# A two-layer decoder step: the input norm's root moved from the rows to the products

### Which function is being tuned?

```
def rmsnorm(x, g):
    y = x * rsqrt(mean(x * x, axis=-1, keepdims=True) + EPS)
    return y * g

def in_proj(x, g1, w_in, av_g, qn_g, kn_g):
    z = rmsnorm(x, g1) @ w_in                    # (tokens, 1024) @ (1024, 2560)
    a = gelu(z[..., :1024]);  u = a[..., :512];  va = rmsnorm(a[..., 512:], av_g)
    q = z[..., 1024:1536];  k = z[..., 1536:2048];  vb = z[..., 2048:]
    return u, va, rmsnorm(q, qn_g), rmsnorm(k, kn_g), vb
```

### Which lines change?

`hn` is no longer written with scaled rows: TensorE turns x itself, and the root is applied to the products. ScalarE takes it as a per-partition scale in emptying the banks of k, v, q and va. For the gate blocks u and us, where tokens lie along the free side, the roots must lie along it too: VectorE writes five diagonal matrices of roots (`diagonals`), TensorE multiplies them by a matrix of ones behind the k products (five small products), VectorE copies the result (`roots`), and in `scale_gates` it multiplies each of the banks of u by it into `tmp`, from which ScalarE takes the gelu. Both buffers lie in `hn`, so its memset is split and the second half moves to step 3 of attention. On SP the load of x tile 1 moves ahead of the second piece of weights. In layer 1 TensorE's idle products start at the landing of the last scatter, and there are nine of them instead of ten.

```diff
 rows = x[:, t, :]                       # in turn_half; was hn[:, t % 2, :] for stage "h1"
@@ SP
+                    if i == 1 and l == 0:
+                        x_load(1)
@@ TensorE
                 if l:
-                    pe.wait_ge(x_ready.sem, l * NT + 1)
-                    keep_busy(10)
+                    Count.layer = l - 1
+                    pe.wait_ge(*y_out[(NSLOT - 1) % 2].at("y", "m", NSLOT - 1))
+                    Count.layer = l
+                    keep_busy(9)
+                def turn_input(t):
+                    if l == 0:
+                        pe.wait_ge(*dve_s.at("blank"))
+                        pe.wait_ge(x_in[t].sem, 16)
+                    turn_rows("h1", t, (x_ready.sem, l * NT + (t + 1)))
...
                 rows("k", 0)
+                pe.wait_ge(*dve_s.at("diagonals"))
+                for t in range(NT):
+                    u, n = ("T0", P) if t < TP else ("T1", NROW)
+                    if t in (0, TP):
+                        claim(u)
+                    mm(bank(u)[:, t % TP * P:t % TP * P + n], ones, diagonals[:, t * P:t * P + n], inc=...)
                 rows("v", 1)
@@ ScalarE
-                        nc.scalar.copy(dst[:, t, :], bank(u)).then_inc(*read[u].inc("z", name, t))
+                        nc.scalar.mul(dst[:, t, :], bank(u), stat["rs"][:, t:t + 1]).then_inc(*read[u].inc("z", name, t))
...
-                        nc.scalar.activation(catT[:, j, 0:TP * P], bank("F"), ACT.Gelu_apprx_tanh).then_inc(*read["F"].inc(name, j))
+                        act.wait_ge(*read["F"].at(name, j))
+                        nc.scalar.activation(catT[:, j, 0:TP * P], tmp[:, :], ACT.Gelu_apprx_tanh).then_inc(*act_s.inc(name, j))
@@ VectorE
                         if t == NT - 1:
                             sums("k", 0)
-                        scaled(t)
                         turned(t)
                     sums("k", 1)
                     constants()
+                vec.memset(ones, 1.0)
+                for t in range(NT):
+                    dve.wait_ge(*pool_c.at("rs1", t))
+                    ins = vec.tensor_scalar(diagonals[:, t * P:(t + 1) * P], ident, stat["rs"][:, t:t + 1], None, ALU.mult)
+                ins.then_inc(*dve_s.inc("diagonals"))
...
+                def scale_gates(name, j):
+                    dve.wait_ge(*full["F"].at(name, j))
...
+                        out, src, by = tmp[:, :], bank("F"), roots[:, 0:TP * P]
+                    before = {("u", 1): ("u", 0), ("u", 2): ("u", 1), ("u", 3): ("u", 2), ("us", 0): ("u", 3)}.get((name, j))
+                    if before:
+                        dve.wait_ge(*act_s.at(*before))
+                    vec.tensor_tensor(out, src, by, ALU.mult).then_inc(*read["F"].inc(name, j))
```

More of the change, by code:

```diff
@@ L262, in program @@
                   v[:, 0:TP, :].rearrange("p t n -> p (t n)"), kva[:, 0:TP, :].rearrange("p t n -> p (t n)")]
+        diagonals = hn[:, 0, 0:NT * P]
+        roots, ones = hn[:, 1, 0:TOK], hn[:, 1, TOK:TOK + P]
         rows_of = sb("rows_of", [P, NT, E, 4], BF16)
@@ L690, in turn_half @@
             def turn_half(stage, t, hf):
-                rows = x[:, t, :] if stage == "x" else hn[:, t % 2, :]
+                rows = x[:, t, :]
                 u = f"T{hf}"
@@ L765, in _ @@
                 rows("k", 0)
+                pe.wait_ge(*dve_s.at("diagonals"))
[3 more added lines that the diff above has]
+                        claim(u)
+                    mm(bank(u)[:, t % TP * P:t % TP * P + n], ones, diagonals[:, t * P:t * P + n], inc=full[u].inc("roots") if t >= TP - 1 else None)
                 rows("v", 1)
@@ L1164, in square_heads @@
                         act.wait_ge(*dve_s.at("ssk", NT - 1))
-                    nc.scalar.activation(sqj[at, t % 2, :], bank(u)[at, :], ACT.Square).then_inc(*act_s.inc("sq", name, t))
+                    nc.scalar.activation(sqj[at, t % 2, :], bank(u)[at, :], ACT.Square, scale=stat["rs"][at, t:t + 1]).then_inc(*act_s.inc("sq", name, t))
                 def evacuate(name, dst):
@@ L1185, in _ @@
                 square_heads("q", TP, "S0", LOW)
-                nc.scalar.copy(qz[LOW, TP, :], bank("S0")[LOW, :])
-                nc.scalar.activation(kva[HIGH, TP, :], bank("S0")[HIGH, :], ACT.Gelu_apprx_tanh).then_inc(*read["S0"].inc("z", "qva"))
+                nc.scalar.mul(qz[LOW, TP, :], bank("S0")[LOW, :], stat["rs"][LOW, TP:TP + 1])
+                nc.scalar.activation(kva[HIGH, TP, :], bank("S0")[HIGH, :], ACT.Gelu_apprx_tanh, scale=stat["rs"][HIGH, TP:TP + 1]).then_inc(*read["S0"].inc("z", "qva"))
                 act.wait_ge(*read["S0"].at("z", "qva"))
@@ L1202, in large @@
                         act.wait_ge(*dve_s.at("ssq", NT - 1))
-                    nc.scalar.activation(kva[:, j, :], bank("F"), ACT.Gelu_apprx_tanh).then_inc(*read["F"].inc(name, j))
+                    nc.scalar.activation(kva[:, j, :], bank("F"), ACT.Gelu_apprx_tanh, scale=stat["rs"][:, j:j + 1]).then_inc(*read["F"].inc(name, j))
                     act.wait_ge(*read["F"].at(name, j))
@@ L1434, in _ @@
                 vec.tensor_reduce(stat["lam"][:, 0:2], groups(tmp[:, 0:2 * DK], 2, DK), AX.X, ALU.add).then_inc(*dve_s.inc("lamdot"))
-                link(vec.memset(hn[:, :, :], 0.0))
+                dve.wait_ge(*full["T0"].at("roots"))
+                vec.tensor_copy(roots[:, 0:TP * P], bank("T0")).then_inc(*read["T0"].inc("roots"))
+                dve.wait_ge(*full["T1"].at("roots"))
+                vec.tensor_copy(roots[:, TP * P:TP * P + NROW], bank("T1")[:, 0:NROW]).then_inc(*read["T1"].inc("roots"))
+                link(vec.memset(hn[:, 0, :], 0.0))
                 for t in range(2, NT):
```

54 lines of the change are left out of this document (33 added, 21 removed).

### What does the profiler show before the change?

How to read it: one execution, slowest core, us unless ns; L and a number is a source line. 1 busy time by engine, 2 the same in 40 slices (tenths; PEclk the granted TensorE clock), 3 DMA queues, 4 the chain that set the end, 5 groups by cost and what they waited for, 6 DMA issues and landing times.

```text
span 1020.8 us, 13578 instructions
## 1 busy us (share of the span) xinstructions
PE 962.5 (94%) x4918; PEld 495.4 (49%) x4918; DVE 440.4 (43%) x1154; ACT 233.3 (23%) x483; POOL 191.5 (19%) x265
## 2 busy tenths in 40 slices
PE   6999999999998999999599999999989989999991
PEld 4444455556456444434254344655555554444340
DVE  2403122566346466551343111345563565555523
ACT  2101255542001011111121114555220011111110
POOL 2333201331101111111125031022220011111100
PEclk9999999999998999999899999999999999999996
DMA  8716003342511979998742150134252059799946
GB/s 335 267 31 257 1 1 129 103 146 91 220 42 63 383 259 370 420 421 328 240 144 83 49 209 1 68 109 160 63 208 103 21 222 367 274 381 412 403 153 209
DMA packets 39769, 197.72 MB, mean 194 GB/s; under 512 B 7632, under 2 KB 7760, under 8 KB 23824
## 3 DMA queue, kind: packets, MB, share of 16 engines
q1 hardware_dynamic: 19744, 136.22, 34.0%
q0 software_dynamic: 15888, 45.87, 12.8%
q10 hardware_dynamic: 4064, 14.68, 4.0%
HBM read 177.35 MB, written 29.88 MB: 203 GB/s over the span
## 4 chain that ended last, share of the span: by engine, by line
PE 84%; DVE 6%; DMA 4%; issue 2%; POOL 1%; ACT 1%; POOLq 0%; SPq 0%; ACTq 0%; DVEq 0%
PE ps L673 77%; PE ps L671 6%; DMA cat<-y_rows 1%; DMA x<-in_xp 1%; POOL st L517 1%; PE ps L688 1%; DMA y_rows<-hn,isca 1%; DVE cat L1720 1%; DVE hT L1393 0%; DMA hT<-h_rows,igat 0%; DVE tmp L1542 0%; DVE st L1543 0%; ACT hn L1306 0%; DVE st L1510 0%; DVE o_sb L1530 0%
## 5 line engine op out<-in xcount | busy, mean ns | idle before, releaser
L673 PE MATMUL ps<-ring,hT 128*128 128x512 f32 (+2 forms) x1056 | 382.4, 595 | 2.9 <-DVE hT L1393 2.5
L673 PEld LDWEIGHTS ps<-ring,hT 128*128 128x128 f32 (+2 forms) x1056 | 148.9, 166 | 198.1 <-issue 196.9
L673 PE MATMUL ps<-ring,cat 128*128 128x512 f32 (+2 forms) x560 | 195.4, 596 | 2.6 <-ACT hn L1306 2.4
L673 PEld LDWEIGHTS ps<-ring,cat 128*128 128x128 f32 (+2 forms) x560 | 72.9, 162 | 82.3 <-issue 79.4
L617 POOL DMA_INDIRECT y_rows<-hn,isca x28 | 28.1, 1003 | 250.1 <-ACT hn L1306 219.5
L673 PE MATMUL ps<-hT,ring 128*128 128x512 f32 (+1 forms) x256 | 71.8, 437 | 0.3 <-ACT cat L1194 0.3
L515 POOL TENSOR_SCALAR st<-st 128x1 f32<-128x1 f32 (+3 forms) x60 | 16.3, 272 | 282.2 <-ACT sqj L1150 106.4
L517 POOL TENSOR_TENSOR st<-st,half 128x1 f32<-128x1 f32 (+3 forms) x60 | 62.5, 1042 | 11.6 <-POOL st L515 11.1
L1861 DVE TENSOR_TENSOR hT<-ps,par 128x512 f32<-128x512 f32 x56 | 36.0, 685 | 56.0 <-PE ps L671 55.6
L1414 DVE TENSOR_REDUCE st<-sqj 128x8 f32<-128x512 f32 x20 | 13.5, 681 | 108.3 <-ACT sqj L1165 108.2
L1306 ACT COPY hn<-ps 128x1024 f32<-128x1024 f32 x28 | 28.4, 1013 | 118.3 <-PE ps L673 118.3
(11 more groups left out here) (249 smaller groups left out, 1172.7 us busy)
## 6 DMA issues: line engine op xcount, KB each, us to landing
ring<-in_w SPq DMA_DIRECT2D x82, 1024.0 KB
kc<-in_w SPq DMA_DIRECT2D x12, 1024.0 KB
vc<-in_w SPq DMA_DIRECT2D x10, 1024.0 KB
v<-in_w SPq DMA_DIRECT2D x10, 1024.0 KB
kva<-in_w SPq DMA_DIRECT2D x10, 1024.0 KB
kc<-in_ck POOLq DMA_DIRECT2D x32, 256.0 KB, 3.6
vc<-in_cv POOLq DMA_DIRECT2D x32, 256.0 KB, 3.2
h_rows<-qk ACTq DMA_DIRECT2D x10, 512.0 KB, 2.6
```

The lines of the kernel that those rows point to most:

```text
L673: ins = pe.matmul(out, lhsT, rhs, start=start, stop=stop, skip_group_check=loose)
```

### How long did it take before?

| | |
|---|---|
| median of 3 runs | 1022.73 us |
| lowest, highest | 1018.94, 1022.89 us |
| profiled execution | 1022.66 us, span 1020.8 us |
| mean granted TensorE clock over the span | 0.982 |
| TensorE busy | 962.5 us (94%) |
| VectorE, ScalarE, GpSimd busy | 440.4, 233.3, 191.5 us |

### What was expected?

TensorE, busy 94% of the span, was taken as the bound; layer 0 +2.5, layer 1 -1.9 and gate banks +0.8 sum to +1.4 us on 1022.66, giving 1024.1, range 1020 to 1028.5.

### What happened to the run time?

Change in run time: +0.47%.

| | median | lowest to highest | executions |
|---|---|---|---|
| kernel before | 1021.13 us | 1018.94 to 1022.89 | 13 |
| kernel after | 1025.63 us | 1023.21 to 1028.06 | 13 |

The ratio is 1.0047, with a 95% interval of 1.0035 to 1.0058. In microseconds that is 4.8 (3.6 to 5.9) slower: at the edge of what counts here as no change, inside the range of the forecast, and 1.5 us above the forecast's own number. So the sum of +1.4 us came out too small. Between these two profiles the difference is only 1.7 us: one pair of profiles hides most of the loss.

The account below looks back on a forecast made before the run.

Parts of the forecast that it names:

- Start of layer 0: Tile 1 of x, loaded earlier and turned without scaled rows, no longer keeps TensorE waiting: gain 0.97 us.
- The diagonals, layer 0: After the k pass TensorE waits 2.2 us for VectorE's casts, memset and five diagonals, plus 0.25 to restart: 2.5 us.
- The products: Products with the ones behind the k pass cost TensorE 1.04 us per layer that nothing hides.
- Start of layer 1: Squares, root and scaling leave the path, so the first k product starts at 511.63 instead of 515.68: gain 4.05 us.
- The diagonals, layer 1: With only one reduction ahead of the diagonals, TensorE waits 0.83 plus 0.25 us, and products take 1.04.
- Emptying by ScalarE: Scaled activations replace copies when emptying banks, about 0.6 us per 512 columns, covered by 6.9 us per bank: zero cost.
- The gate banks: VectorE's scaling of the u and us banks before the gelu costs +0.4 us per layer, 0.8 in all.
- Rival A: Granted clock falls at TensorE's new idle places: 1027.4 us if once (chance 0.20), 1030.6 if at both layers' starts (0.05).
- Rival B: The half-clock stretch at 316 to 322.5 does not come: about 3 us less, 1021; chance 0.12.
- Rivals C: VectorE is late at a gate bank and TensorE stands at u 1; 5 us late in both layers gives 1034; chance 0.03.
- D: Start of layer 1 does not gain, because T0 and T1 are emptied late or tile 1 lands later: 1028; chance 0.05.
- E: Diagonals are cheap or casts shorter than they look, wait in layer 0 under 1 us: 1022; chance 0.10.

Follow-up runs that it names:

- profiles a, b and c of before: Three further profiled executions of the unchanged kernel before, nothing edited: 1018.31, 1019.92 and 1019.10 us.
- after, profile a: A second profiled execution of the changed kernel, nothing further edited: 1024.69 us.
- after, profile b: A third profiled execution of the changed kernel, nothing further edited: 1026.80 us.
- products behind v: Changed kernel with the five products of ones and diagonals moved from behind the k pass to behind the v pass: ratio 0.9989 to the kernel before, median 1019.47 us.
- diagonals before casts: Changed kernel with VectorE's three casts of layer 0 put behind the five diagonals instead of ahead: ratio 1.0016 to the kernel before, median 1022.38 us.
- roots by DMA: Changed kernel without diagonals, ones and five products; ScalarE's queue writes the roots to memory and reads them back: ratio 0.9971 to the kernel before, median 1018.07 us.
- idle products in F: Changed kernel with layer 1's nine idle products claiming bank F instead of J: ratio 1.0044 to the kernel before, median 1024.33 us.
- order alone: Kernel before with tile 1 loaded earlier, idle products from the last scatter's landing and earlier emptying by VectorE, root still on rows: ratio 1.0001, median 1020.13 us.
- DMA and six idle: Changed kernel with roots sent through memory and six idle products in layer 1 instead of nine: ratio 0.9965, median 1016.41 us against 1020.38 before.

### Why the number was near and the sum was short

The stretches of each kernel's profile, less the mean of the profiles a, b and c of before (107.49, 38.81, 12.21, 107.43, 38.81), should add up to what was timed:

| kernel | layer 0: k, v, q | gates | landing | layer 1: k, v, q | gates | sum | timed, us |
|---|---|---|---|---|---|---|---|
| after | +3.62 | +0.27 | -3.31 | +2.21 | +0.27 | +3.1 | +4.8 (3.6 to 5.9) |
| after, profile a | +3.68 | +0.27 | -3.13 | +2.20 | +0.27 | +3.3 | |
| after, profile b | +5.33 | +0.27 | -2.93 | +2.21 | +0.27 | +5.2 | |
| products behind v | +1.01 | +0.27 | -3.13 | +1.07 | +0.27 | -0.5 | -1.1 (-2.6 to 0.3) |
| diagonals before casts | +2.31 | +0.27 | -3.24 | +2.21 | +0.28 | +1.8 | +1.6 (0.4 to 2.9) |
| roots by DMA | -0.05 | +0.27 | -3.55 | +0.01 | +0.27 | -3.1 | -3.0 (-4.4 to -1.5) |
| idle products in F | +5.22 | +0.28 | -4.21 | +4.10 | +0.27 | +5.7 | +4.5 (2.9 to 6.2) |
| order alone | -0.05 | 0 | -1.72 | +0.01 | 0 | -1.8 | +0.1 (-1.5 to 1.7) |
| DMA and six idle | -0.05 | +0.27 | -4.04 | +0.01 | +0.27 | -3.5 | -3.6 (-4.9 to -2.2) |

"Timed" is the ratio less one, times the 1020 us of before. Six of the seven timed kernels agree within the interval (for the kernel after, the three sums average 3.8); the order alone does not. Now the steps of the prediction, one after the other. Between the two profiles that it stands on the stretches add up to +1.9 us (2.48 - 3.28 + 2.20 + 0.54), near the +1.4 forecast; the loss that was timed is 4.8. That the range still held the result is in part luck: its start was 1.5 us too high and its sum 3.4 us too low.

- **Start of layer 0, gain 0.97: the step that failed.** Its first half held: tile 1 lands earlier and its turn does not wait. But the 0.98 us of the earlier trace rows are in one of four profiles of before. The three others don't have them, so against these the gain is zero, and layer 0 costs 3.65 us; against the profile that the prediction read it costs 2.48, the 2.5 that was forecast. One execution's late DMA had been read as a property of the kernel.
- **The diagonals, layer 0: wait 2.2.** Measured 2.29, 2.35 and 2.30, with 0.20 us per diagonal (1.03 for five). The mechanism with the casts is shown by the kernel that moved them. The restart was taken as 0.25 and is 0.32: 2.61 us went with the wait of 2.29, and 1.14 with that of 0.82 in layer 1.
- **The products, 1.04 per layer.** Measured 1.06.
- **Start of layer 1, gain 4.05: mis-sized by 0.7 to 1.1.** It gave 2.9 to 3.3. The step had the idle products start "just ahead of the loads", at the landing. The claim of bank J lets them start only at ScalarE's signal behind its five loads, 2.5 us later, and nine of them at half clock then outlast the arrival of x. The two kernels that cured this reached 8.00 and 8.17 us, what the forecast had (8.13). The turn was forecast at 508.1 and stands at 512.40, the first product at 511.6 and stands at 514.85. One of the forecast's own signs of being wrong came with it: the granted clock is 0.50 from 511 to 512.9, while the late idle products and the first transposes run. The first k products still ran at full clock (5.39 us for twelve records).
- **The diagonals, layer 1: wait 0.83 and products 1.04.** Measured 0.82, and +2.21 for the whole pass where 2.1 was forecast.
- **Emptying by ScalarE, zero.** It runs longer than the 0.6 that was taken (0.68, below), and costs nothing: TensorE's list of waits has no new one for these banks.
- **The gate banks, +0.4 per layer.** Measured +0.27. The rows of TensorE at u 3 and `va 0`, to be read beside the earlier trace rows:

```profile
144.37 7.13 PE L677 MATMUL ps<-hT,ring 128*128 128x512 f32 x16 [0.25 <-DVE tmp L1497]
...
163.55 7.13 PE L677 MATMUL ps<-ring,hT 128*128 128x512 f32 x16 [0.41 <-ACT ring L1271]
```

u 3 waits 0.25 instead of 0.15 (+0.1, as forecast), and `va 0` 0.41 instead of 0.15 (+0.26, forecast +0.4). u 1 starts 0.18 us earlier behind the turn of the k heads (12.15 instead of 12.33), as forecast (-0.2); small pieces make up the rest.

- **Rival A, the clock.** It had a chance of a quarter and was true in part, at the place in layer 0 that it named. Of the four profiles with a wait of 2.2 to 2.35 us (after, its profiles a and b, idle products in F) two had the half clock behind it, for 1.6 and 1.7 us, half of the price that the rival had. None of the four with a wait of 0.97 us or none at that place (diagonals before casts, products behind v, and the two by DMA) had it, and none of the four of before. If half of the executions have it, it is 0.8 us on the mean: an estimate from four profiles. At the start of layer 1, its other place, no profile of after had it. The Trainium skill, "TensorE: Matmul & The Clock Gate", says under "HAM oscillation" that a long enough wait of TensorE brings the throttle back, so that what follows starts cold. Profile b of after shows this behind 2.30 us, and the first profile does not behind 2.29. The prediction's sentence on a gap of 1.8 us rests on no row: the stand that it had forecast was 2.6 us, and 1.14 was measured.
- **Rival B, the stretch at 316.** The half clock at 316 to 323 is in three of the four profiles of before (6.8, 3.4 and 3.4 us long) and in none of the three of after, as B said. But it is back in three of the five other kernels that have the whole change and keep the values (products behind v and diagonals before casts 6.8, roots by DMA 3.4), so it goes with when things arrive and not with the change as such. And near 820 us, at the same work of layer 1, all three profiles of after have half clock for 3.4 to 6.8 us and two of the four of before. It gained no time: from the first product of `va 0` of layer 0 to the landing it is 342.5 us on the mean of the four of before and 342.6 on that of the three of after, where B had 3 us less.
- **Rivals C, D and E.** VectorE was never late at a gate bank by more than 0.25 us. D came true in part: about a fifth of the gain at layer 1 is missing, but what is late are TensorE's own idle products, and not T0, T1 or tile 1 as D had it. E did not happen.

So the sum of what was forecast, corrected: layer 0 +3.65, gates +0.27 twice, start of layer 1 -3.1, diagonals and products of layer 1 +2.2, the clock +0.8, together +4.1 of the 4.8 measured. For the rest there are two candidates. The first product of layer 0 starts at 12.23 on the mean of the four profiles of before, and at 13.00 on the mean of the eight profiles of kernels that have the whole change and keep the values, between 12.09 and 13.59. The idle products ahead of it go over to full speed sooner or later in an execution. The ranges overlap, the reordered kernel before has 13.09 too, and no run here isolates it: whether the change moves it is open. The second is a stretch that the table leaves out, from the first product of `va 0` of layer 1 to the end: 358.4 us on the mean of the four profiles of before (357.4 to 358.9) and 359.2 on that of the three of after (359.1 to 359.4). The other kernels with the change have 357.0 to 359.1 there, so this is open too.

### What carries over to other kernels?

A root moved from the rows to the products is worth its place only if its way back to them costs TensorE nothing: here the same change is 4.8 us slower with the roots made by five products that wait for VectorE, about even (-1.1 us, -2.6 to 0.3) with those products behind the next pass, and 3.0 us faster with the roots sent through memory (3.6 with fewer idle products as well). A wait of a microsecond for a transfer should be found in a second profile of the same kernel before it is booked as a gain. Idle products that are meant to lift the clock are themselves on the path (no run here leaves them out): they have to start early enough, end when the data arrive, and claim a bank whose last reader is done.

### What did the runs show of the hardware?

**The scale from SBUF costs ScalarE 0.1 us.** ScalarE's groups by shape at 60 to 120 us, the kernel before and the kernel after (count, busy us, mean ns):

```profile
L1173 ACT COPY cat<-ps 128x512 f32<-128x512 f32 x4 | 2.3, 579 | 0.0
```

```profile
L1192 ACT ACTIVATE cat<-ps,st 128x512 f32<-128x512 f32 x4 | 2.7, 679 | 0.0
```

The same bank takes 679 ns instead of 579 to empty. The name of the operation changes too, but the squares of the heads, an ACTIVATE in both kernels, go from 597 to 687 ns for the same 128x512 with only the scale added. The Trainium skill, "ScalarE: Activation LUTs", under "What ACT_TABLE_LOAD costs", has about 93 ns for each operand of one value per partition; the trace agrees with 100.

**The granted clock behind a short stand of TensorE is not settled by its length.** Behind 2.2 to 2.35 us at the same place it stayed full twice (2.29 and 2.35) and fell to half twice (2.20 and 2.30), at a cost of 1.6 to 1.7 us.

**A DMA of 640 single numbers is slow to land.** 2.5 KB from SBUF to memory took 10.7 us from issue to landing; the 320 KB that come back as rows took 3.1 (one kernel, two of each).
